# The last output product of a transformer stack ends token tile by token tile, with its layer norm divided anew among the engines

### What is the reference?

```python
def layer_norm(x, g, b):
    mu = jnp.mean(x, axis=-1, keepdims=True)
    var = jnp.mean(jnp.square(x - mu), axis=-1, keepdims=True)
    return (x - mu) * lax.rsqrt(var + LN_EPS) * g + b

def retention_branch(x, w_in, w_out):
    ...
    o = group_norm_heads(o).reshape(B, S, RET_V_WIDTH)
    y = o * jax.nn.silu(gate)
    return jnp.einsum('bse,ed->bsd', y, w_out)

def second_block(x, ...):
    ...
    h = layer_norm(DEEPNORM_ALPHA * h + y, ln_gain[i], ln_bias[i])
```

### What does the change do?

The last output product is cut at its sixth contraction tile. The first six are multiplied as before, in four column blocks of three chunks, and added to `res`. The last chunk of each column block is held in the four weight slots, and the products run first for token tile 0 over the four column blocks, then for token tile 1, each into one of the four accumulator banks. VectorE adds each piece to `res` with a running sum along the row (`accum_out`), and gets the mean from those sums. ScalarE computes the variance by one Square over 2048 columns with the mean as bias. GpSimd keeps the addition of epsilon and the power, now on one column per tile. VectorE centres and scales both tiles in halves of 1024 columns. Stores go out tile 0 first.

```diff
--- before.py
+++ after.py
@@ -61,7 +61,7 @@
 TAIL = 3 * TAIL_STRIDE + 6
 HALF_AT = 8
 RET_STRIDE, RET_TAIL_STRIDE = 10, 8
-OUT_PARTS = ((1, 0), (1, D // 2), (0, 0), (0, D // 2))
+OUT_PARTS = ((0, 0), (0, D // 2), (1, 0), (1, D // 2))
 
 
 L1_CHUNKS = 16 + 2 + 16 + 24 + 16 + 24 + 8 + 8
@@ -187,6 +187,8 @@
         minus = sb("minus", [FOX_HEADS, P])
         stats = sb("stats", [P, TOK, 4, 6])
         mv = sb("mv", [P, TOK, 2])
+        row_sums = sb("row_sums", [P, TOK, NOUT])
+        row_stat = sb("row_stat", [P, TOK, 4])
 
 
         spare = z[:, 4:6, :, :].rearrange("p b t c -> p (b t c)")
@@ -245,6 +247,8 @@
         c_ready, out_ready = sem("c_ready"), [sem(f"out_ready{k}") for k in range(len(OUT_PARTS))]
         pd_mm, pd_sb, py_mm, py_hi, py_lo = (sem(n) for n in ("pd_mm", "pd_sb", "py_mm", "py_hi", "py_lo"))
         out_sem = sem("out_sem")
+        row_mm, row_add, row_mean = sem("row_mm"), sem("row_add"), sem("row_mean")
+        row_var, row_eps, row_pow, row_centred = (sem("row_" + n) for n in ("var", "eps", "pow", "centred"))
         f_abs, f_exp, f_log, f_mm = (sem(n) for n in ("f_abs", "f_exp", "f_log", "f_mm"))
         want, got, added, pc = sem("power_want"), sem("power_got"), sem("power_added"), sem("power_const")
         W_RET = 4 + FOX_GROUPS + 1
@@ -289,6 +293,10 @@
 
             eng.wait_ge(drained[0], blk.plus(1).over(2).at())
             eng.wait_ge(drained[1], blk.over(2).at())
+
+        def row_bank(nb):
+
+            return acc[nb // 2][nb % 2][:]
 
         block = ctx.enter_context(nc.Block())
 
@@ -379,7 +387,8 @@
             with sp.Fori(1, RET_GROUPS) as i:
                 g = ret_in(Count(RET_0 + RET_IN - per, per, i), i)
                 out_blocks(g, ret_out_v, i * 8 - 8, 8)
-            out_blocks(Count(TOTAL - RET_OUT), ret_out_v, 8 * RET_GROUPS - 8, 8)
+            out_blocks(Count(TOTAL - RET_OUT), ret_out_v, 8 * RET_GROUPS - 8, 6)
+            out_blocks(Count(TOTAL - NOUT), ret_out_v, 8 * RET_GROUPS - 2, 2)
 
             def store(k, t, c):
                 sp.wait_ge(out_ready[k], 1)
@@ -453,11 +462,13 @@
                     var_power(Count(W_RET - 2 + h, 2, i), GN_EPS)
             for h in range(RET_PAIR):
                 var_power(Count(W_RET + RET_HEADS - 2 + h), GN_EPS)
-            var_power(Count(W_RET + RET_HEADS), LN_EPS)
-            for h in range(2):
-                pool.wait_ge(ln_scaled, h + 1)
-                c = slice(h * D // 2, (h + 1) * D // 2)
-                nc.gpsimd.tensor_tensor(res[:, 0, c], res[:, 0, c], gbc[:, 1, c], ALU.add).then_inc(out_ready[2 + h], 1)
+            for t in range(TOK):
+                pool.wait_ge(row_var, t + 1)
+                nc.gpsimd.tensor_tensor(row_stat[:, t, 2:3], row_stat[:, t, 2:3], pconst[:, 1:2], ALU.add)\
+                    .then_inc(row_eps, 1)
+                pool.wait_ge(row_eps, t + 1)
+                nc.gpsimd.tensor_tensor(row_stat[:, t, 3:4], row_stat[:, t, 2:3], pconst[:, 2:3], ALU.pow)\
+                    .then_inc(row_pow, 1)
 
 
 
@@ -877,8 +888,28 @@
 
             pe.wait_ge(r_lo, RET_HEADS - 1)
 
-            out_blocks(Count(TOTAL - RET_OUT), Count(RET_B + 10 * RET_GROUPS - 4), 0, 8, last_head, 0,
-                       (x_hi, x_lo))
+            last = RET_B + 10 * RET_GROUPS - 4
+            out_blocks(Count(TOTAL - RET_OUT), Count(last), 0, 6, last_head, 0, (x_hi, x_lo))
+
+            def rows_out(t, nb):
+
+                if t == 0:
+                    pe.wait_ge(lo_done, TOTAL - NOUT + nb + 1)
+                    block_out(pe, Count(last + 2 + nb // 2))
+                else:
+                    pe.wait_ge(row_add, nb + 1)
+                o, slot = row_bank(nb), (TOTAL - NOUT + nb) % SPLIT
+                for k in range(KC):
+                    wh, wl = w_hi[:, slot, k * COL:(k + 1) * COL], w_lo[:, slot, k * COL:(k + 1) * COL]
+                    xh, xl = x_hi[:, 6 + k, t * P:(t + 1) * P], x_lo[:, 6 + k, t * P:(t + 1) * P]
+                    mm(o, xh, wh, k == 0, False)
+                    mm(o, xh, wl, False, False)
+                    done = mm(o, xl, wh, False, k == KC - 1)
+                done.then_inc(row_mm, 1)
+
+            for t in range(TOK):
+                for nb in range(NOUT):
+                    rows_out(t, nb)
 
 
 
@@ -1238,11 +1269,10 @@
                 ret_group(i, none)
             ret_group(RET_GROUPS - 1, ret_slots(Count(RET_HEADS - 2), x_hi, RET_TAIL_STRIDE))
             slots(Count(TOTAL - RET_OUT), 16, none)
-            act.wait_ge(got, W_RET + RET_HEADS + 1)
-            act.wait_ge(ln_centred, 1)
-            for h in range(2):
-                c = slice(h * D // 2, (h + 1) * D // 2)
-                a_(res[:, 0, c], res[:, 0, c], ACT.Copy, scale=rstd[:, 0:1]).then_inc(ln_scaled, 1)
+            for t in range(TOK):
+                act.wait_ge(row_mean, 2 * t + 2)
+                a_(z[:, 0:2, :, :].rearrange("p b t c -> p (b t c)"), res[:, t, :], ACT.Square, scale=D ** -0.5,
+                   bias=row_stat[:, t, 1:2], accum_out=row_stat[:, t, 2:3]).then_inc(row_var, 1)
 
 
 
@@ -1787,19 +1817,60 @@
                 ret_group(i)
             ret_group(RET_GROUPS - 1, ret_slots(Count(RET_HEADS - 2), RET_HEADS - 2, x_hi, x_lo, RET_TAIL_STRIDE))
             last = RET_B + 10 * RET_GROUPS - 4
-            out_slots(Count(TOTAL - RET_OUT), Count(last), 8, after=stats_after(last))
-
-            row_norms(W_RET + RET_HEADS)
+            out_slots(Count(TOTAL - RET_OUT), Count(last), 6)
+            split(Count(TOTAL - 1), 0)
+            block_out(v, Count(last + 2))
+            block_out(v, Count(last + 3))
+
+            def row_add_out(t, nb):
+
+                v.wait_ge(row_mm, NOUT * t + nb + 1)
+                c = slice(nb * COL, (nb + 1) * COL)
+                V.scalar_tensor_tensor(res[:, t, c], row_bank(nb), 1.0, res[:, t, c], ALU.mult, ALU.add,
+                                       accum_out=row_sums[:, t, nb:nb + 1]).then_inc(row_add, 1)
+
+            def row_means(t):
+
+                v.wait_ge(row_add, NOUT * (t + 1))
+                V.tensor_reduce(row_stat[:, t, 0:1], row_sums[:, t, :], AX, ALU.add).then_inc(row_mean, 1)
+                v.wait_ge(row_mean, 2 * t + 1)
+                V.tensor_scalar(row_stat[:, t, 1:2], row_stat[:, t, 0:1], -(D ** -1.5), None, ALU.mult)
+                V.tensor_scalar(row_stat[:, t, 0:1], row_stat[:, t, 0:1], 1.0 / D, None, ALU.mult).then_inc(row_mean, 1)
+
+            def row_centre(t, h):
+
+                if h == 0:
+                    v.wait_ge(row_mean, 2 * t + 2)
+                    v.wait_ge(row_var, t + 1)
+                c = slice(h * D // 2, (h + 1) * D // 2)
+                V.scalar_tensor_tensor(res[:, t, c], res[:, t, c], row_stat[:, t, 0:1], gbc[:, 0, c],
+                                       ALU.subtract, ALU.mult).then_inc(row_centred, 1)
+
+            def row_scale(t, h):
+
+                v.wait_ge(row_pow, t + 1)
+                v.wait_ge(row_centred, 2 * t + h + 1)
+                c = slice(h * D // 2, (h + 1) * D // 2)
+                V.scalar_tensor_tensor(res[:, t, c], res[:, t, c], row_stat[:, t, 3:4], gbc[:, 1, c],
+                                       ALU.mult, ALU.add).then_inc(out_ready[2 * t + h], 1)
+
+            for nb in range(NOUT):
+                row_add_out(0, nb)
+            row_means(0)
             v.wait_ge(ln_full, 64)
-            for t in range(TOK):
-                V.scalar_tensor_tensor(res[:, t, :], res[:, t, :], mv[:, t, 0:1], gbc[:, 0, :],
-                                       ALU.subtract, ALU.mult).then_inc(ln_centred, 1)
-            v.wait_ge(ln_centred, 2)
-            v.wait_ge(got, W_RET + RET_HEADS + 1)
-            for k, (t, c) in enumerate(OUT_PARTS[:2]):
-                c = slice(c, c + D // 2)
-                V.scalar_tensor_tensor(res[:, t, c], res[:, t, c], rstd[:, t:t + 1], gbc[:, 1, c],
-                                       ALU.mult, ALU.add).then_inc(out_ready[k], 1)
+            row_add_out(1, 0)
+            row_add_out(1, 1)
+            row_add_out(1, 2)
+            row_centre(0, 0)
+            row_add_out(1, 3)
+            row_means(1)
+            row_centre(0, 1)
+            row_scale(0, 0)
+            row_scale(0, 1)
+            row_centre(1, 0)
+            row_centre(1, 1)
+            row_scale(1, 0)
+            row_scale(1, 1)
 
 
 NAMES = ["x", "w_in", "pool_w", "w_out", "w_up", "w_down", "fox_w_in_2", "fox_b_f_2", "fox_w_out_2",
```

### What does the profiler show before the change?

How to read it: one execution, slowest core, us unless ns; L and a number is a source line. 1 busy time by engine, 2 the same in 40 slices (tenths; PEclk the granted TensorE clock), 3 DMA queues, 4 the chain that set the end, 5 groups by cost and what they waited for, 6 DMA issues and landing times.

```text
span 2405.0 us, 30705 instructions
## 1 busy us (share of the span) xinstructions
PE 2365.3 (98%) x10819; PEld 1940.0 (81%) x10819; DVE 1487.9 (62%) x1945; ACT 1155.9 (48%) x1531; POOL 52.1 (2%) x58
## 2 busy tenths in 40 slices
PE   8999999999999999999999999998999999999996
PEld 7788888888888888887878888877888888888885
DVE  5566576666676666678555555567656456456466
ACT  5444545555555555554444444445444444434442
POOL 0000000000000000000000000000000000000001
PEclk9999999999999999999999999999999999999998
DMA  8556546666665666658965985545755655665643
GB/s 271 151 161 210 164 153 183 188 185 190 184 182 183 192 190 193 185 182 187 172 179 173 164 162 178 167 136 152 232 175 175 187 173 175 199 184 165 194 158 114
DMA packets 223000, 429.88 MB, mean 179 GB/s; under 512 B 17208, under 2 KB 17428, under 8 KB 222272
## 3 DMA queue, kind: packets, MB, share of 16 engines
q1 hardware_dynamic: 221232, 420.27, 60.7%
q0 software_dynamic: 1456, 8.32, 0.9%
q10 hardware_dynamic: 224, 0.10, 0.0%
HBM read 426.47 MB, written 2.10 MB: 178 GB/s over the span
## 4 chain that ended last, share of the span: by engine, by line
PE 95%; DVE 3%; DMA 1%; ACT 0%; issue 0%; POOL 0%; DVEq 0%; SPq 0%; ACTq 0%; POOLq 0%
PE acc L468 88%; PE mix L468 4%; PE mix L739 1%; DVE w_lo L1277 1%; PE mix L525 1%; DVE res L1288 1%; PE mix L570 0%; DMA raw<-in_fox_w_in 0%; PE mix L591 0%; PE mix L816 0%; PE mix L838 0%; DMA res<-in_x 0%; PE mix L606 0%; DVE res L1795 0%; POOL rstd L407 0%
## 5 line engine op out<-in xcount | busy, mean ns | idle before, releaser
L1277 DVE TENSOR_TENSOR w_lo<-raw,w_hi 128x1024 fp32r<-128x1024 f32 x795 | 968.6, 1222 | 596.6 <-ACT w_hi L889 592.1
L889 ACT ACTIVATE w_hi<-raw 128x1024 fp32r<-128x1024 f32 x795 | 840.1, 1059 | 763.8 <-PE acc L468 708.3
L468 PE MATMUL acc<-w_hi,x_hi 128*128 128x512 f32 x2368 | 944.7, 399 | 0.1
L468 PE MATMUL acc<-w_hi,x_lo 128*128 128x512 f32 x2368 | 924.6, 390 | 0.0
L468 PE MATMUL acc<-w_lo,x_hi 128*128 128x512 f32 x2368 | 923.0, 390 | 0.0
L468 PEld LDWEIGHTS acc<-w_hi,x_hi 128*128 128x128 f32 x2368 | 445.5, 188 | 96.4 <-issue 8.6
L468 PEld LDWEIGHTS acc<-w_hi,x_lo 128*128 128x128 f32 x2368 | 445.1, 188 | 95.7
L468 PEld LDWEIGHTS acc<-w_lo,x_hi 128*128 128x128 f32 x2368 | 446.0, 188 | 88.7 <-issue 1.4
L468 PE MATMUL acc<-w_hi,y_hi 128*128 128x512 f32 x800 | 316.4, 395 | 3.3 <-DVE y_lo L1411 1.9
L468 PE MATMUL acc<-w_hi,y_lo 128*128 128x512 f32 x800 | 311.7, 390 | 0.0
L468 PE MATMUL acc<-w_lo,y_hi 128*128 128x512 f32 x800 | 311.5, 389 | 0.0
(11 more groups left out here) (161 smaller groups left out, 1053.7 us busy)
## 6 DMA issues: line engine op xcount, KB each, us to landing
raw<-in_ret_w_in SPq DMA_DIRECT2D x192, 512.0 KB, 4.1
raw<-in_w_up SPq DMA_DIRECT2D x176, 512.0 KB, 4.4
raw<-in_fox_w_in SPq DMA_DIRECT2D x128, 512.0 KB, 4.9
raw<-in_w_down SPq DMA_DIRECT2D x88, 512.0 KB, 4.1
raw<-in_w_in SPq DMA_DIRECT2D x80, 512.0 KB, 3.6
raw<-in_ret_w_out SPq DMA_DIRECT2D x64, 512.0 KB, 3.9
raw<-in_w_out SPq DMA_DIRECT2D x32, 512.0 KB, 3.6
raw<-in_fox_w_out SPq DMA_DIRECT2D x32, 512.0 KB, 4.1
```

The lines of the kernel that those rows point to most:

```text
L468: return nc.tensor.matmul(o, l, r, start=start, stop=stop)
L889: return nc.scalar.activation(o, i_, f, **kw)
L1277: V.tensor_tensor(w_lo[:, a, :], raw[:, g.base % RAW, :], w_hi[:, a, :], ALU.subtract)\
```

### How fast was the old version?

| what | value |
|---|---|
| time before, median of 3 runs | 2408.4 us (2406.29 to 2409.66) |
| profiled execution, its own span | 2405.0 us |
| PE busy | 2365.3 us, 98% |
| DVE busy | 1487.9 us, 62% |
| ACT busy | 1155.9 us, 48% |
| POOL busy | 52.1 us, 2% |
| chain that ended last | PE 95%, DVE 3%, DMA 1% |
| last run of products in that chain (line 468, both token tiles) | 192 matmuls in 43.55 us |
| additions from the accumulators to `res` (line 1288, 128x512) | 208, mean 685 ns |

### What was predicted before the run?

TensorE bounds the kernel until its last product at 2385.0 us; VectorE's 10.4 us and the last store's 3.1 us end it at 2398.5 instead of 2405.0, 6.5 us less: 2402.0 us, range 2399.0 to 2406.0 us.

### Did it help?

The edit hardly moved the run time (-0.26%).

| | before | after |
|---|---|---|
| median | 2406.79 us (7 runs) | 2399.87 us (7 runs) |
| lowest to highest | 2405.41 to 2409.66 us | 2399.17 to 2401.75 us |
| ratio of the runs | | 0.9974, 95% interval 0.9964 to 0.9984 |
| span of the profiled execution | 2405.0 us | 2397.1 us |

What follows compares the result with a forecast made beforehand.

Steps and rivals of the forecast that it cites:

- VectorE's work behind the last product: After the last output product: first centring's rest, last addition, mean and seven half-row passes, 10.4 us, ending at 2395.4 us.
- the stores behind that: At the kernel's end: only one store left to go after VectorE's last scaling, 3.1 us to landing, at 2398.5 us.
- the price of the power on GpSimd: In the norm behind the last product: GpSimd's power takes 2.6 us beside a busy VectorE.
- The products would not be slowed by running tile by tile: In the last output product: same number of products, 24 per token tile at 0.227 us, ending at 2385.0 us again.
- the rest of the first centring: At the last product's end: VectorE is still in tile 0's first centring for 0.6 us.
- the last addition and the mean: On VectorE behind the last product: the last addition takes 0.7 us, the mean an estimated 0.5 us.
- seven half-row passes: On VectorE behind the mean: seven passes over half rows at 1.23 us each, 8.6 us.
- Tile 1's variance and power: On ScalarE and GpSimd behind the last product: they end near 2392 us, before VectorE wants them at about 2393.
- The other side named: VectorE's half-row passes at the contended 3.26 us beside GpSimd: 14.2 us more, 2416.2 us; chance of slower 0.03.
- The smaller risk named: A table load or dearer summed addition leaves a gain under 0.2%; chance of a time within 0.2% was 0.25.

### Why was the prediction right?

The measured gain is 6.9 us where 6.5 us were forecast. The two terms that the time hangs on, VectorE's work behind the last product and the stores behind that, came out within 0.4 and 0.1 us; the price of the power on GpSimd, which lies off that path, missed. The main cause is that the work and the stores left behind the last product got shorter, from 20.0 to 13.1 us, and this has three parts, none of them the whole:

- **VectorE and GpSimd no longer take turns at the end: 4.0 us, of which VectorE pays 2.4 back.** With GpSimd's two bias additions left out of the kernel before, VectorE's two scalings fell from 6.52 to 2.48 us and its end behind the last product from 14.3 to 10.3 us (2401.8 us in all, against 2406.7 us of before on the same chip). VectorE then takes over tile 0's two scalings, and with all four on it, and nothing else changed, it ended at 12.65 us (2402.9 us in all, against 2407.0 us).
- **One store is left behind the last scaling instead of three: 2.4 us.** Before, tile 0's first half was ready at 2394.9 us, but its store waited in the queue behind that of tile 1's second half, which was ready only at 2399.3 us. In the kernel with all four scalings on VectorE each part was stored as it ended, and the time from VectorE's end to the end of the span was 3.3 us instead of 5.7. With tile 1 put first in the queue again, the changed kernel went from 3.15 to 5.81 us there and to 2403.4 us in all, against 2407.0 us of before.
- **Tile 0's statistics and one half-row pass lie under tile 1's products: 2.7 us.** VectorE's end goes from 12.65 to 9.99 us. With the products tile by tile but all of tile 0's norm behind them, it was at 12.98 us, 3.0 us later than in the changed kernel, and the kernel took 2403.4 us. The overlap that gives the change its name is under half of the gain by the profiles and about half by the medians (3.5 us of 6.9).

The parts are differences from one profile to the next, so they add up to the 6.84 us between the first and the last of themselves: 4.04 - 2.39 + 2.36 + 2.66 = 6.67 us, and the last store's way to the end, 3.32 against 3.15 us, gives the rest. The check from the other side is what the changed kernel loses when one part is taken back: 3.0 us for the overlap, 2.7 us for the order of the stores.

Point by point:

- **The products would not be slowed by running tile by tile.** Right: in the changed kernel they run on, one each 0.227 us, and the last output product took 43.78 us before and after. The waits in that stretch, 0.29 to 0.66 us each, are VectorE's for the products, not the other way.
- **VectorE would be busy for 10.4 us behind the last product.** It was 9.99 us: 0.49 us for the rest of the first centring (0.6 forecast), 1.05 us for the last addition and the mean (1.2), 8.45 us for seven half-row passes (8.6). The passes took 1.2 us each, as the same shape does elsewhere in the program. They were not held up, since GpSimd had only single columns to work on.
- **Tile 1's variance and power would be ready before VectorE wants them.** Right, but with more to spare than forecast: the power ended 5.6 us behind the last product (about 7 forecast), 1.9 us before the first scaling of tile 1. The forecast had carried over 2.62 us for the power; it took 1.48 us, and this price is what missed. The power's time here is mostly waiting for VectorE: the one of tile 0, which met VectorE between two additions, took 0.55 us. The forecast did not name the nearer wait: VectorE's centring of tile 1 writes over what ScalarE's Square reads, so it waits for the variance. The variance was over at 2387.72 us and the centring began at 2389.09 us, with 1.4 us to spare.
- **The last store would land 3.1 us after the last scaling.** It was 3.15 us from the end of the scaling to the end of the span, but the 3.1 us came from another place and agree in part by luck. They were the median over four stores, three of which were issued one right behind the other (2.6 to 4.4 us to landing). In the changed kernel each store landed 2.7 us after its issue, and 0.4 us more passed until the end of the span.
- **The other side named was half-row passes at 3.26 us each.** It did not come, and the experiments say why that price does not carry over: 3.26 us is not a slower pass but a pass of 1.2 us behind an addition of 2.3 us on GpSimd.
- **The smaller risk named was a table load or a dearer summed addition.** Neither came: both kernels have three table loads, and the summed addition took 0.69 us, as the plain one, with 0.08 us behind it to read the sum.
- **The time itself** came out at 2399.87 us, 2.1 us under the forecast 2402.0 us. 1.6 us of this is the starting point: the median of before was 2408.4 us in three runs and 2406.79 us in seven. The rest is 0.4 us by which the tail was shorter than its forecast (13.1 us instead of 13.5), and a rounding of 0.1 us, as 2408.4 less 6.5 is 2401.9.

### What carries over to other kernels?

Behind the last product of a kernel, count each engine's work and the stores as a queue of their own: a store that waits in order behind a later part costs its whole transfer, here 1.3 us for 512 KB. Before work is shared out to GpSimd to relieve VectorE, set the two-operand passes of both end to end: two additions on GpSimd and two scalings on VectorE took 7.0 us here, and VectorE alone did all four half-row scalings in 4.9 us. Overlapping a norm with products pays for what it takes off the busiest engine behind them, here the statistics and one pass.

### What did the runs show of the hardware?

GpSimd and VectorE took turns by whole operations when both read two tensors from SBUF: a 1.2 us scaling that began 0.5 us after a GpSimd addition ended 3.25 us after it began, and an addition alone took 2.30 us. The first addition, which came first, was not slowed: it took 2.62 us with the scaling beside it and 2.65 us without, and the scaling took 3.25 us beside it and 1.2 us without. The Trainium skill says in "SBUF — State Buffer", "Who interferes with whom", that a VectorE instruction with two SBUF inputs contends with a GpSimd instruction that reads SBUF, that the port pair the two share is an exclusive lock, and that the order of issue decides who blocks. The traces agree, with these four numbers.

The same turns show on a very small operation. The power over two columns took 2.62 us when it began 0.3 us after a 2.3 us centring on VectorE, both in the kernel before and with VectorE doing all scalings, and 0.70 us where the same shape stands elsewhere in the program (the mean of two); in the changed kernel the power of one column took 1.48 us behind a half-row pass and 0.55 us with none in its way. So most of its length in these profiles is the wait for VectorE's operation in front of it.
